# State-space rounds of a hybrid decoder: tables loaded two rounds ahead, a round's output stored by one transfer, its low part formed on VectorE

## The edit

The tables lie in five buffers, some of them in two pieces, so the tables of round r+3 are asked for behind `xp` of round r; three rounds' tables come before the phase. The output store is one transfer (it was 8), and the load behind it does the rearranging; the rows of the gated unit's weights are loaded in the matching order. The low part of round r-2 is formed on VectorE within round r, between the first scaling and the scan. It was on GpSimd for all but the last round. All `ahead` products stand behind the last round.

```diff
         def s5_tables(s, r):
             sp = s.e
-            if r >= 4:
-                s.after("PE", f"y{r - 2}.1")
-                s.after("DVE", f"xp{r - 2}")
...
             for r in range(SR):
...
                 s.after("ACT", f"ge{r}")
-                for j in range(STEP):
-                    sp.dma_start(keep_y[r].rearrange("(g c) j n -> j c g n", c=G16)[j], yg[G16 * j:G16 * (j + 1), :, :]).then_inc(y_store, 16)
+                sp.dma_start(keep_y[r], yg[:, :, :]).then_inc(y_store, 16)
+                if r + 5 < KT:
+                    store_u(r + 5)
+                if r + 3 < SR:
+                    inputs(r + 3)
+                s.after("DVE", f"xp{r}")
+                if r == 0:
+                    s5_powers(s, 4)
+                if 5 <= r + 3 < SR:
...
+                    s5_tables(s, r + 3)
+                    s5_powers(s, r + 3)
                 if r + 2 < SR:
-                    if r + 2 >= 4:
-                        s5_tables(s, r + 2)
                     samples(r + 2)
...
                 if r:
                     s.after("ACT", f"hi{r - 1}")
-                    s.after("POOL", f"lo{r - 1}")
-                sp.wait_ge(y_store, 16 * STEP * (r + 1))
-                sp.dma_start(yl, keep_y[r].rearrange("p j n -> p (j n)")).then_inc(y_in, 16)
+                    s.after("DVE", f"lo{r - 1}")
+                sp.wait_ge(y_store, 16 * (r + 1))
+                sp.dma_start(yl3, keep_y[r].rearrange("(j c) g n -> (c g) j n", c=G16)).then_inc(y_in, 16)
...
+            def low(r):
+                v.after("ACT", f"hi{r}")
+                if r == 1:
+                    v.after("PE", "y1.1")
+                yt = yl3[:, :, 0:NBLK].rearrange("p j c -> p c j")
+                lt = hlo[:, r, 0:T].rearrange("p (c j) -> p c j", j=STEP)
+                ht_ = hhi[:, r, 0:T].bitcast(F32).rearrange("p (c j) -> p c j", j=STEP)
+                v.go(V.tensor_tensor(lt, yt, ht_, ALU.subtract))
...
                 v.go(V.tensor_tensor(r1[:, 1], r1[:, 1], r2[:, 1], ALU.subtract), f"s{r}.1")
+                if r >= 2:
+                    low(r - 2)
                 for c in range(2):
...
                 outer(r)
-                if r >= 2:
-                    for n in range(2):
-                        ahead(0, n, (r - 2,))
             for n in range(2):
-                ahead(0, n, (KT - 2,))
+                ahead(0, n, range(KT - 2))
             p.after("ACT", f"vv{SR - 1}")
-            ahead(0, 2, range(KT - 1))
-            for n in range(2):
-                ahead(1, n, range(KT - 1))
+            ahead(0, 2, range(KT - 2))
+            ahead(1, 0, range(KT - 2))
             p.after("ACT", f"ge{SR - 1}")
-            ahead(1, 2, range(KT - 1))
+            for n in (1, 2):
+                ahead(1, n, range(KT - 2))
+            for j in range(2):
+                for n in range(NC3):
+                    ahead(j, n, (KT - 2,))
```

More of the change, by code:

```diff
@@ L1554, in build @@
         EEW, HSW = 2 * PQ * NBLK, STEP * UC
-        early = [hraw[:, r, (r + 1) * N:(r + 1) * N + TABW + EEW] for r in range(2)]
-        tabs5 = [early[r][:, 0:TABW] if r < 2 else (tab0, tab1)[r % 2][:, :] for r in range(SR)]
-        ees5 = [early[r][:, TABW:TABW + EEW].rearrange("p (a q n) -> p a q n", a=2, q=PQ) if r < 2 else (ee0, tmp)[r % 2][:, :, :, :] for r in range(SR)]
+        CHW = TABW - TWT
+        e_a, e_b = hraw[:, 0, 0:TWT + CHW + EEW], hraw[:, 1, 0:EEW + TWT + CHW]
+        e_c, e_d = hraw[:, 0, TABW + EEW:TABW + EEW + CHW], hraw[:, 1, TABW + EEW:TABW + 2 * EEW + TWT]
+        tab_a = (e_a[:, 0:TWT], e_a[:, TWT:TABW])
+        tab_b = (e_b[:, EEW:EEW + TWT], e_b[:, EEW + TWT:EEW + TABW])
+        tab_c = (e_d[:, 0:TWT], e_c)
+        tab_d, tab_e = ((t_[:, 0:TWT], t_[:, TWT:TABW]) for t_ in (tab0, tab1))
+        tabs5 = [tab_a, tab_b, tab_c, tab_d, tab_e, tab_c, tab_d, tab_e]
+        ee_a, ee_b, ee_c = (t_.rearrange("p (a q n) -> p a q n", a=2, q=PQ) for t_ in (e_a[:, TABW:TABW + EEW], e_b[:, 0:EEW], e_d[:, TWT:TWT + EEW]))
+        ee_d = ee0[:, :, :, :]
+        ees5 = [ee_a, ee_b, ee_c, ee_d, ee_a, ee_c, ee_d, tmp]
         hs = [hraw[:, k, KT * N - HSW:KT * N].rearrange("p (j n) -> p j n", j=STEP) for k in range(2)]
-        wtl = [t_[:, 0:TWT].rearrange("p (a q n) -> p a q n", a=2, q=PQ) for t_ in tabs5]
-        cpl = [t_[:, TWT:TWT + TCP].rearrange("p (a q k c) -> p a q k c", a=2, q=PQ, c=G16) for t_ in tabs5]
-        htl = [t_[:, TCP + TWT:TABW].rearrange("p (g n) -> p g n", n=P) for t_ in tabs5]
+        wtl = [t_[0].rearrange("p (a q n) -> p a q n", a=2, q=PQ) for t_ in tabs5]
+        cpl = [t_[1][:, 0:TCP].rearrange("p (a q k c) -> p a q k c", a=2, q=PQ, c=G16) for t_ in tabs5]
+        htl = [t_[1][:, TCP:CHW].rearrange("p (g n) -> p g n", n=P) for t_ in tabs5]
         yl = ab[:, :, :].rearrange("p a n -> p (a n)")[:, 0:STEP * XC]
@@ L1569, in build @@
         keep_u = nc.dram_tensor("keep_u", (SR, P, STEP, UC), F32, kind="Internal").ap()
-        keep_y = nc.dram_tensor("keep_y", (SR, P, STEP, XC), F32, kind="Internal").ap()
+        keep_y = nc.dram_tensor("keep_y", (SR, P, 2 * PQ, XC), F32, kind="Internal").ap()
         keep_ht = keep_tab[:, :, TCP + TWT:TABW].rearrange("r (c j) (q g n) -> r j g c q n", j=STEP, g=2, n=P)
@@ L1753, in table_act_drain, with s5_powers @@
             A.dma_start(keep_tab[r, :, TWT:TWT + TCP], cp[:, :, :, :, :].rearrange("p a q k c -> p (a q k c)")).then_inc(cp_kept, 16)
+        def s5_powers(s, r):
+            s.e.dma_start(ees5[r], keep_ee[r]).then_inc(tab_in[r], 16)
         def s5_tables(s, r):
             sp = s.e
-            if r >= 4:
-                s.after("PE", f"y{r - 2}.1")
-                s.after("DVE", f"xp{r - 2}")
[L1760 to L1764, removed]
+            sp.dma_start(tabs5[r][0], keep_tab[r, :, 0:TWT]).then_inc(wt_in[r], 16)
+            sp.dma_start(tabs5[r][1], keep_tab[r, :, TWT:TABW]).then_inc(tab_in[r], 16)
         def s5_early(s):
@@ L1770, in s5_early @@
             s.begin("s5", 0)
[L1771 to L1775, removed]
+            sp.wait_ge(ee_kept, 16 * 3)
+            sp.wait_ge(cp_kept, 16 * 3)
+            sp.wait_ge(wt_kept, 16 * 3)
+            sp.wait_ge(kk_kept, 32 * STEP * 3)
+            for r in range(3):
                 s5_tables(s, r)
+                s5_powers(s, r)
         def s5_sync(s, more_weights):
@@ L1780, in s5_sync, with store_u @@
             s.begin("s5", 0)
+            def store_u(kt):
+                s.after("DVE", f"hs{kt}")
+                sp.dma_start(keep_u[kt], hs[kt % 2]).then_inc(u_store[kt], 16)
             def inputs(r):
-                if r >= 3:
-                    s.after("PE", f"y{r - 3}.1")
                 sp.wait_ge(u_store[r], 16)
@@ L1793, in samples @@
                 sp.dma_start(xp[r % 2][:, :, :, NBLK + 1:XC], dr["s5i"][r]).then_inc(xp_in[r], 16)
-            def store_u(kt):
-                s.after("DVE", f"hs{kt}")
-                sp.dma_start(keep_u[kt], hs[kt % 2]).then_inc(u_store[kt], 16)
             for who in ("PE", "ACT", "DVE"):
@@ L1813, in s5_sync @@
             store_u(3)
-            s5_tables(s, 2)
             store_u(4)
             inputs(2)
+            s5_tables(s, 3)
+            s5_powers(s, 3)
+            s5_tables(s, 4)
             more_weights()
             for r in range(SR):
[L1819 to L1824, removed]
-                s.after("ACT", f"ge{r}")
-                for j in range(STEP):
-                    sp.dma_start(keep_y[r].rearrange("(g c) j n -> j c g n", c=G16)[j], yg[G16 * j:G16 * (j + 1), :, :]).then_inc(y_store, 16)
+                s.after("ACT", f"ge{r}")
+                sp.dma_start(keep_y[r], yg[:, :, :]).then_inc(y_store, 16)
[7 more added lines that the diff above has]
+                if 5 <= r + 3 < SR:
+                    if r + 3 == SR - 1:
+                        s.after("DVE", f"hs{KT - 1}")
+                    s5_tables(s, r + 3)
+                    s5_powers(s, r + 3)
                 if r + 2 < SR:
-                    if r + 2 >= 4:
-                        s5_tables(s, r + 2)
                     samples(r + 2)
@@ L1863, in sample_states @@
                     g.do(G.tensor_tensor(sto[o][:, c, :, 1:1 + B], sml[:, 0], vv[:, c, :, XC:UC], ALU.add), f"smp{r}")
-            def low(r):
-                g.after("ACT", f"hi{r}")
-                low_y(g, G, r)
             sample_states(0)
             for r in range(SR):
-                if r >= 2:
-                    low(r - 2)
                 if r + 1 < SR:
@@ L1876, in s5_pool @@
                     g.do(G.tensor_copy(sto[r % 2][:, c, :, 0], xp[r % 2][:, c, :, NBLK]), f"sto{r}")
-            low(SR - 2)
             g.end()
[L1880 to L1885, removed]
         def s5_dve(v):
@@ L1902, in scaled @@
                 v.go(V.scalar_tensor_tensor(ho[:, STEP - 1, XC:UC], x[:, kt, T:N], gains[:, 2, kt:kt + 1], n_r[:, T:N], ALU.mult, ALU.mult), f"hs{kt}")
+            def low(r):
[6 more added lines that the diff above has]
```

(19 more changed lines are left out.)

## The computation

```python
lb_re, lb_im = mag * jnp.cos(a_im * dt), mag * jnp.sin(a_im * dt)
...
bu_re = jnp.einsum('gpc,blgc->blgp', bb_re, u)
bu_im = jnp.einsum('gpc,blgc->blgp', bb_im, u)
pr, pi, sr, si = lax.associative_scan(s5_combine, (ar, ai, bu_re, bu_im), axis=1)
...
y = (jnp.einsum('gcp,blgp->blgc', c_re, st_re) - jnp.einsum('gcp,blgp->blgc', c_im, st_im)
     + d_skip.reshape(S5_GROUPS, S5_GROUP) * u)
y = jax.nn.gelu(y.reshape(bsz, L, D_MODEL))
pg = y @ w_glu
out = pg[..., :D_MODEL] * jax.nn.sigmoid(pg[..., D_MODEL:])
```

## Baseline

| What | Before |
|---|---|
| median of 3 runs (lowest, highest) | 3387.69 us (3378.39, 3393.73) |
| profiled execution, its time and its span | 3394.04 us, 3392.3 us |
| TensorE busy over the span | 93% |
| state-space rounds, from the first `inner` to the end of the last `ahead` | about 2237.8 to 2414.5 us |
| start of table loads of two following rounds, in the chain | 2338.58 and 2358.95 us |
| `outer` right behind `inner`, first product to gelu | 2347.22 to about 2353.9 us |
| `outer` of the last round, behind idle time | 2381.69 to 2391.34 us |
| granted TensorE clock at 2350.00 to 2352.50 and 2382.50 to 2385.00 us | 1.00 and 0.50 |

### One profiled run, no edit

One profiled execution on the slowest core, in us unless ns is written; L12 is line 12 of the kernel. 1 busy time (PEld: TensorE's weight loads), 2 busy tenths in 40 slices (PEclk: granted clock), 3 DMA queues, 4 the chain that ended last, 5 costly groups with the idle time before them and its releaser, 6 DMA issues.

```text
span 3392.3 us, 69094 instructions
## 1 busy us (share of the span) xinstructions
PE 3162.7 (93%) x29895; PEld 2979.7 (88%) x29895; DVE 1908.6 (56%) x4225; ACT 810.6 (24%) x1845; POOL 872.1 (26%) x776
## 2 busy tenths in 40 slices
PE   5999999999999999799999999965897999999998
PEld 4879888888888897699999999954797999999997
DVE  5556666666666666587677776376224232334235
ACT  3334344343444343311011100122102100000001
POOL 2202121121212121123333333234331323333331
PEclk7979999999999998899999999977898999999999
DMA  3111212111212111111222222356110111111111
GB/s 97 50 54 54 72 59 66 59 59 59 65 56 68 59 59 56 36 38 60 71 71 85 71 87 74 115 171 193 53 50 26 44 50 44 50 44 50 44 50 63
DMA packets 111326, 223.46 MB, mean 66 GB/s; under 512 B 24880, under 2 KB 59184, under 8 KB 110000
## 3 DMA queue, kind: packets, MB, share of 16 engines
q1 hardware_dynamic: 82400, 177.66, 16.9%
q10 hardware_dynamic: 28624, 41.38, 3.7%
HBM read 177.86 MB, written 41.14 MB: 65 GB/s over the span
## 4 chain that ended last, share of the span: by engine, by line
PE 86%; DVE 8%; ACT 2%; DMA 1%; issue 1%; POOL 1%; SPq 1%; POOLq 0%; DVEq 0%; ACTq 0%
PE ps L224 33%; PE ps L632 16%; PE ps L1375 15%; PE ps L718 5%; PE ps L666 2%; PE ps L240 1%; PE ps L693 1%; PE ps L686 1%; PE ps L659 1%; PE ps L644 1%; PE ps L650 1%; PE ps L699 1%; PE ps L706 1%; PE ps L1973 1%; PE ps L1959 1%
## 5 line engine op out<-in xcount | busy, mean ns | idle before, releaser
L224 PE MATMUL ps<-hhi,whi 128*128 128x344 f32 x2376 | 763.2, 321 | 6.3 <-DVE hlo L348 3.5
L224 PE MATMUL ps<-hhi,wlo 128*128 128x344 f32 x2376 | 760.4, 320 | 0.0
L224 PE MATMUL ps<-hlo,whi 128*128 128x344 f32 x2376 | 759.6, 320 | 0.0
L2209 POOL TENSOR_TENSOR wtick<-wtick 128x1 f32<-128x1 f32 x213 | 52.4, 246 | 2345.0 <-PE ps L224 791.1
L2212 POOL TENSOR_TENSOR wlo<-wraw,whi 128x1024 fp32r<-128x1024 f32 x213 | 532.6, 2501 | 17.1
L224 PEld LDWEIGHTS ps<-hhi,whi 128*128 128x128 f32 x2376 | 448.1, 189 | 9.1 <-DVE hlo L348 3.8
L224 PEld LDWEIGHTS ps<-hhi,wlo 128*128 128x128 f32 x2376 | 447.8, 188 | 0.0
L224 PEld LDWEIGHTS ps<-hlo,whi 128*128 128x128 f32 x2376 | 447.5, 188 | 0.1
L632 PE MATMUL ps<-hhi,whi 128*128 128x344 f32 x1152 | 385.6, 335 | 1.8 <-DVE tg L1058 1.8
L632 PE MATMUL ps<-hhi,wlo 128*128 128x344 f32 x1152 | 369.5, 321 | 0.0
L632 PE MATMUL ps<-hlo,whi 128*128 128x344 f32 x1152 | 369.0, 320 | 0.0
(11 more groups left out here) (395 smaller groups left out, 5199.0 us busy)
## 6 DMA issues: line engine op xcount, KB each, us to landing
wraw<-in_w SPq DMA_DIRECT2D x213, 512.0 KB, 3.5
dwork<-keep_rows SPq DMA_DIRECT2D x64, 256.0 KB, 3.6
S<-in_sin ACTq DMA_DIRECT2D x16, 512.0 KB, 3.9
drw<-keep_del SPq DMA_DIRECT2D x32, 256.0 KB, 3.4
out_sout<-S ACTq DMA_DIRECT2D x16, 512.0 KB, 2.7
tab<-keep_tab SPq DMA_DIRECT2D x6, 1088.0 KB, 6.8
keep_u<-hraw SPq DMA_DIRECT2D x8, 580.0 KB, 3.6
uu<-keep_u SPq DMA_DIRECT2D x8, 580.0 KB, 6.8
```

The costliest lines, as they stand in the source:

```text
L224: ins = nc.tensor.matmul(out, w, r[:, kt, blk(n)], start=k == 0, stop=k == 3 * KT - 1)
L2209: G.tensor_tensor(wtick[:, 1:2], wtick[:, 0:1], wtick[:, 0:1], ALU.add)
```

## A guess before measuring

The prediction took a ring of waits, not an engine, to bound the rounds. About +9 (five rounds), some +3 (colder outers), -2.6 (end) and a few us early summed to about +12: 3400 us, range 3383 to 3414.

## Measured

The edit hardly moved the run time (+0.41%).

The changed kernel takes 3403.58 us (median of 17 runs, 3391.16 to 3420.65), the kernel before 3390.07 us (median of 17 runs). The ratio is 1.0041, with a 95% interval of 1.0029 to 1.0053: slower by some 14 us, or 0.41%, which is clear of noise. One run of before stood far out at 3932.28 us and is not in the ratio.

What follows compares the result with a forecast made beforehand.

Steps and rivals of the forecast that it cites:

- The old ring: Middle rounds before: a 20.4 us ring of waits through gelu, eight store issues (3.7), tables (4.4), inner and outer products.
- A new ring: Middle rounds after: outer products, gelu, high part, low part, scan, scaling back wait in a circle; 19.1 us with 6.7 us outers.
- The clock makes it dearer than the old one: Middle rounds: TensorE idles some 7 us ahead of each outer, clock 0.50 at first, outers 9.65 us, round 22.1 us.
- The sum of the middle rounds: Five rounds at +1.7 us each make about +9 us.
- The first rounds: Rounds 0 to 2 end about as before; colder outers in rounds 2 and 7 some +3, VectorE's added work a few us.
- Behind the last round: End of the phase: 126 products in 20.5 us without the wait, against 23.1 us before, -2.6 us.
- an allowance for the early rounds: Early rounds may lose a few us more to VectorE's added work, within the sum of about +12 us.
- The rival: Strongest way to no loss: clock stays up over the gaps, ring takes 19.1 us, kernel ends at about 3381 us.

## Looking back

### Why the prediction was right

The prediction was 3400 us, slower; measured was 3403.58 us. The main cause of the loss is the place of the low part on VectorE, between the first scaling and the scan. It makes each round's states wait for the high part of round r-2, which ScalarE issues only behind the gelu of round r-1, and that gelu needs the states of round r-1. With only that moved behind the states, every instruction kept, the kernel took 3353.95 us, 50 us less; with the low part back on GpSimd and the rest of the change in place, 3355.90 us.

- *The old ring opens.* It was said that the eight store issues and the wait for tables leave the path. Right: TensorE's waits for tables between the gelus of rounds 2 and 7 went from 35.3 us to none, and the output store is issued in 0.33 us, where the eight before took 3.7 us. With the low part off VectorE's path, all the other parts of the change together were worth 31 us against before; none was tried alone.
- *A new ring closes.* It was said to hold outer products, gelu, high part, low part, scan and states, and to take 19.1 us with warm outer products. Right: the chain after has just these pieces, and with the idle time of TensorE filled by products that nothing reads, a warm round took 18.3 us.
- *The clock makes it dearer than the old one.* It was said that idle time of some 7 us right ahead of the outer products costs their clock, 9.65 us in place of 6.7, and a round 22.1 us. Measured: idle for 6.3 to 12 us, a clock of 0.50 at each start, 10.1 us on average (60.4 over six rounds), and 21.7 us a round. The one price hides a spread of 8.0 to 11.4 us: in three of the six bursts the clock stayed at 0.50 to the end. With that idle time filled by products that nothing reads, the kernel took 3386.51 us, par with before (ratio 0.9995), so this term turns par into a loss. The kernel before had idle time too, 8.7 to 9.0 us in each of four rounds, but ahead of the inner products: those took 4.13 us in place of 2.20 warm, and the outer products behind them ran almost wholly warm (about 6.7 us).
- *The sum of the middle rounds*, forecast at some +9 us (five rounds, from 20.4 to 22.1 us): +9.5 in the traces, and this closeness is partly luck. Before, the last of the five took 17.1 us and not 20.4, so that they averaged 19.8; with the change they averaged 21.7 and not 22.1. The two misses largely cancel.
- *The first rounds*, forecast at some +3 us for a colder outer in round 2 (it was also put down for round 7, whose outer had been cold before) and a few more for VectorE's work. The stretch to the gelu of round 2 grew by 4.4 us. Its parts differ: the outer products of round 2 took 11.37 us in place of 6.7, while those of round 0 took 8.49 in place of 11.31, a difference of clock that the forecast did not have. VectorE's added work was not measured by itself.
- *Behind the last round*, forecast at -2.6 us: -3.4. The 126 products ran at 0.157 us each with no wait.
- *The size.* Forecast +12 against the three runs known then (3387.69), of which the named terms make 9 to 10 and an allowance for the early rounds the rest; measured +13.5 against the median of 17. The rival, a clock that stays up and 3381 us, did not come about by itself. With the idle time filled, and two of six bursts still partly cold, it is 3386.51 us; with all six warm some 3381 us would be left (an estimate: 22.3 us off 3403.58). So the rival failed on its condition: the clock did not stay up.

What the prediction did not price is what the change would be worth without the one misplaced operation: some 33 us less than before (3353.95 against 3387.12).

### What to carry to other kernels

When an operation moves to another engine, follow its operand back: if what it waits for is made, by way of any engine, from that engine's own earlier result, the move closes a ring, and everything that stands behind it on that engine becomes part of that ring. Put such an operation behind the result that the other engines wait for; here that was worth 50 us with the same instructions in another order. And price idle time of TensorE by where it lies: here 6 to 12 us ahead of the outer products cost them their clock, 8.0 to 11.4 us in place of 6.35, on the path.

### What the runs showed that was not expected

- The clock can fall behind short gaps too. With TensorE's idle time filled by products that nothing reads, gaps of 2.4 to 2.5 us remained ahead of the outer products in three rounds. In one of them the outer products stayed warm (6.34 us from start to gelu), in two the clock fell within about 1 us behind the gap (10.61 and 7.92 us). What decides it was not tried. TensorE's timeline of that kernel (start, us, operation, idle before), where the third line is cold:

```profile
2296.95 0.74 PE L1981 MATMUL ps<-xp,tab 64*128 64x137 f32 x8 [2.48 <-DVE xp L1944]
...
2315.22 0.74 PE L1981 MATMUL ps<-xp,tab 64*128 64x137 f32 x8 [2.43 <-DVE xp L1944]
...
2316.88 1.29 PE L1981 MATMUL ps<-xp,tab 64*128 64x137 f32 x8
...
2356.39 0.74 PE L1981 MATMUL ps<-xp,tab 64*128 64x137 f32 x8 [2.52 <-DVE xp L1944]
```

- With the low part behind the states, a new wait comes up: GpSimd waited 38.1 us in five rounds for the store of the sample states. In one round that wait stands in the chain, as a transfer of 4.72 us and eight small operations of GpSimd behind it. The outer products behind it ran cold, and that round took 17.6 us. It was not taken further.
